# RG-LRU stage: seven early and three late modulation pieces loaded into arena columns that are free at that time

## What was changed

Twelve places for pieces are listed where six were. Pieces 0 to 2 keep theirs; pieces 3 to 6 go to columns 4096 to 8192, which the stage writes later; pieces 7 to 20 use the three old places; pieces 21, 22 and 23 go to columns 0 to 3072, which the stage has read by then. SyncE issues pieces 0 to 4 together, 5 and 6 with the next two units, and 21 to 23 at unit 11, after waits for the last reads of those columns; ScalarE no longer issues any of the first 24. ScalarE gets a wait for the use of piece 6 before it writes columns 6144 to 8192.

```diff
--- before.py
+++ after.py
@@ -149,7 +149,7 @@
     pieces, taken = {}, {}
     sums = {2: [(2, 0)], 5: [(2, 1)], 6: [(3, 0)], 7: [(3, 1)], 11: [(4, 0)]}
     loads = {}
-    for n, h in zip(range(NB, 21), (4, 4, 4, 5, 6, 7, 8, 9, 9, 9, 10, 10, 10, 10, 10, 11, 11, 11)):
+    for n, h in zip(range(5, 24), (3, 4, 6, 7, 8, 9, 9, 9, 10, 10, 10, 10, 10, 11, 11, 11, 11, 11, 11)):
         loads.setdefault(h, []).append(n)
 
 
@@ -205,10 +205,13 @@
 
 
         bgr = [AR[:, 8192 + 1024 * i:9216 + 1024 * i] for i in range(NB)] + [AR[:, 7168:8192], z[:, 0, :], z[:, 1, :]]
+        bgr += [AR[:, i:i + 1024] for i in (4096, 5120, 6144, 0, 1024, 2048)]
 
         def place(n):
 
-            return (n - 24) % 6 if 24 <= n < 72 else n % NB
+            if n < 24:
+                return (0, 1, 2, 6, 7, 8, 3)[n] if n < 7 else (n - 7) % NB if n < 21 else n - 12
+            return (n - 24) % 6 if n < 72 else n % NB
 
         def rows_of(n):
             return bgr[place(n)].rearrange("p (a b) -> p a b", a=2)
@@ -245,7 +248,7 @@
         s_ac, s_dv, s_po = sem("s_ac"), sem("s_dv"), sem("s_po")
         s_raw = [sem(f"s_raw{i}") for i in range(NR)]
         s_gb = [sem(f"s_gb{i}") for i in range(2)]
-        s_bg = [sem(f"s_bg{i}") for i in range(NB)]
+        s_bg = [sem(f"s_bg{i}") for i in range(len(bgr))]
         s_ba = [sem(f"s_ba{i}") for i in range(6)]
         s_pv, s_c0, s_c1, s_cm, s_adr, s_x, s_gl, s_out = (
             sem(f"s_{n}") for n in ("pv", "c0", "c1", "cm", "adr", "x", "gl", "out"))
@@ -1395,6 +1398,7 @@
                 q.wait_ge(*on("nsp"))
                 q.wait_ge(*now(s_ac))
                 sp4, nsp = small("sp4", 8), small("nsp8", 8)
+                q.wait_ge(*on("pieceused", 6))
                 for hf in range(2):
                     for c in range(4 * hf, 4 * hf + 4):
                         ac.activation(rg_aa[:, c, :], rg_rr[:, c, :], ACT.Exp, scale=nsp[:, c:c + 1]).then_inc(*up(s_ac))
@@ -1432,9 +1436,7 @@
                 result(2)
                 result(3)
                 warm(ACT.Sqrt)
-                load(21)
                 unit(h + 10)
-                load(22, 23)
                 unit(h + 11)
 
             def gla(n):
@@ -2535,9 +2537,13 @@
                 sp.dma_start(gb[r % 2][:, :], rows[r].broadcast_to([P, D])).then_inc(*up(s_gb[r % 2], ("row", r), by=16))
 
             def piece(n):
-                if n >= NB:
+                if last_in_place(n) is not None:
                     q.wait_ge(*on("pieceused", last_in_place(n)))
-                sp.dma_start(rows_of(n), A2[n, :, :, :]).then_inc(*up(s_bg[n % NB], ("piece", n), by=16))
+                if n in (21, 22):
+                    q.wait_ge(*on("gated", 3))
+                if n == 23:
+                    q.wait_ge(*on("rgroot", 0))
+                sp.dma_start(rows_of(n), A2[n, :, :, :]).then_inc(*up(s_bg[place(n)], ("piece", n), by=16))
 
 
             rows_at = {}
@@ -2559,7 +2565,7 @@
                         *up(s_x, ("x", 0, 0), ("x", 0, 1), by=16))
                     row(0)
                 if h == 2:
-                    for n in range(NB):
+                    for n in range(5):
                         piece(n)
                     row(1)
                 if h == FIRST[1]:
```

## What the kernel has to compute

```python
c_act = jax.nn.silu(c)
for i in range(DEPTH):
    mod = (c_act @ ada_w[i] + ada_b[i])[:, None, :]
    sh_m, sc_m, gt_m, sh_f, sc_f, gt_f = jnp.split(mod, 6, axis=-1)
    h = rmsnorm(x, norm_g[i, 0]) * (1.0 + sc_m) + sh_m
    y = rglru_mixer(h, ...)          # i = 0; a GLA mixer for i = 1
    x = x + gt_m * rmsnorm(y, norm_g[i, 1])
    h = rmsnorm(x, norm_g[i, 2]) * (1.0 + sc_f) + sh_f
    y = conv_ffn(h, ...)
    x = x + gt_f * rmsnorm(y, norm_g[i, 3])

def rglru_mixer(h, w_in, conv_w, conv_b, wa, ba, wx, bx, lam, w_out):
    gate_br, x_br = jnp.split(h @ w_in, 2, axis=-1)
    x_br = causal_dwconv(x_br, conv_w, conv_b)
    r, i_g = sigmoid(x_br @ wa + ba), sigmoid(x_br @ wx + bx)   # in 4 diagonal blocks
    a = jnp.exp(-RG_C * r * softplus(-lam))
    u = jnp.sqrt(1 - a * a) * (i_g * x_br)
    hs = scan(a, u)                  # h_t = a_t h_(t-1) + u_t
    return (gelu(gate_br) * hs) @ w_out
```

## The kernel as it stood

| what | value |
|---|---|
| time, median of 3 runs | 2731.41 us (2726.36 to 2732.51) |
| the profiled execution: its time | the profile gives its span, 2727.5 us |
| TensorE busy | 2651.0 us (97%) |
| VectorE busy | 1017.6 us (37%) |
| ScalarE busy | 1386.9 us (51%) |
| GpSimd busy | 1972.7 us (72%) |
| mean DMA rate | 191 GB/s |
| RG-LRU stage and the boundary behind it | about 48 to 147 us of the span |
| VectorE's idle time before L1774, released by a load of a piece, 45 to 220 us | 7.5 us in 3 waits |
| ScalarE's squares of the first token half's sum (L1198) | 131.80 to 132.83 us |

### One profiled run, no edit

How to read it: one execution, slowest core, us unless ns; L and a number is a source line. 1 busy time by engine, 2 the same in 40 slices (tenths; PEclk the granted TensorE clock), 3 DMA queues, 4 the chain that set the end, 5 groups by cost and what they waited for, 6 DMA issues and landing times.

```text
span 2727.5 us, 35975 instructions
## 1 busy us (share of the span) xinstructions
PE 2651.0 (97%) x15016; PEld 2269.8 (83%) x15016; DVE 1017.6 (37%) x1695; ACT 1386.9 (51%) x1666; POOL 1972.7 (72%) x432
## 2 busy tenths in 40 slices
PE   6999989999999999999999999999999999999998
PEld 4889977899888778888888888888888888877887
DVE  6868867543212452121124311212441121244312
ACT  3754544555544555454454544544544454445543
POOL 3767764787887738878875688887658878774885
PEclk8999989999999999999999999999999999999999
DMA  8869843555554526546553455554425555443553
GB/s 331 309 230 353 311 157 108 191 213 182 200 193 175 181 88 223 188 170 216 186 197 137 160 186 194 192 192 177 155 111 199 192 193 192 179 179 115 194 192 108
DMA packets 80390, 521.78 MB, mean 191 GB/s; under 512 B 8908, under 2 KB 9292, under 8 KB 24420
## 3 DMA queue, kind: packets, MB, share of 16 engines
q1 hardware_dynamic: 72884, 492.72, 49.9%
q10 hardware_dynamic: 7344, 26.74, 2.5%
HBM read 518.38 MB, written 1.05 MB: 190 GB/s over the span
## 4 chain that ended last, share of the span: by engine, by line
PE 89%; DVE 6%; ACT 2%; DMA 1%; issue 0%; POOL 0%; SPq 0%; DVEq 0%; ACTq 0%
PE acc L555 17%; PE acc L594 17%; PE mb L532 11%; PE cb L532 11%; PE cb L507 10%; PE cb L534 6%; PE mb L534 6%; PE mb L647 2%; PE acc L872 1%; DVE hT L1875 1%; PE acc L507 1%; PE cb L833 1%; PE mb L857 1%; PE cb L647 1%; ACT whi L1184 1%; DMA raw<-in_w 1%
## 5 line engine op out<-in xcount | busy, mean ns | idle before, releaser
L2512 POOL TENSOR_TENSOR wlo<-raw,whi 128x2048 fp32r<-128x2048 f32 x428 | 1972.5, 4621 | 731.4 <-ACT whi L1184 667.3
L1184 ACT ACTIVATE whi<-raw 128x2048 fp32r<-128x2048 f32 x428 | 818.4, 1915 | 582.5 <-PE cb L532 251.3
L555 PE MATMUL acc<-whi,ARR 128*128 128x512 f32 x1312 | 366.5, 391 | 0.0
L532 PE MATMUL cb<-hT,whi 128*128 128x512 f32 x1280 | 335.4, 393 | 0.0
L532 PE MATMUL mb<-hT,whi 128*128 128x512 f32 x1280 | 334.1, 393 | 0.1
L555 PEld LDWEIGHTS acc<-whi,ARR 128*128 128x128 f32 x1312 | 245.6, 188 | 53.0 <-issue 2.9
L507 PE MATMUL cb<-hT,whi 128*128 128x256 f32 x1536 | 281.1, 285 | 0.0
L594 PE MATMUL acc<-whi,hT 128*128 128x512 f32 x960 | 270.8, 390 | 8.7 <-DVE hT L1875 7.4
L532 PEld LDWEIGHTS mb<-hT,whi 128*128 128x128 f32 x1280 | 230.2, 189 | 43.9 <-issue 3.1
L532 PEld LDWEIGHTS cb<-hT,whi 128*128 128x128 f32 x1280 | 229.6, 189 | 40.5
L1944 DVE TENSOR_TENSOR cb<-cb,AR 128x512 f32<-128x512 f32 x80 | 56.0, 700 | 552.8 <-ACT AR L1192 552.7
(11 more groups left out here) (332 smaller groups left out, 3367.6 us busy)
## 6 DMA issues: line engine op xcount, KB each, us to landing
raw<-in_w SPq DMA_DIRECT2D x436, 1024.0 KB, 4.8
AR<-in_a ACTq DMA_DIRECT2D x35, 512.0 KB, 6.2
AR<-in_a SPq DMA_DIRECT2D x29, 512.0 KB, 5.7
z<-in_a ACTq DMA_DIRECT2D x16, 512.0 KB, 6.8
gb<-in_lng SPq DMA_DIRECT2D x12, 512.0 KB, 5.7
gb<-in_lnb SPq DMA_DIRECT2D x12, 512.0 KB, 6.5
gb<-in_normg SPq DMA_DIRECT2D x8, 512.0 KB, 7.6
x<-in_x SPq DMA_DIRECT2D x1, 1024.0 KB, 8.4
```

Source lines behind the costliest of these rows:

```text
L532: ins = pe.matmul(to[j], wh[:, w], hT[:, k, :], start=k == 0, stop=k == 7)
L555: ins = pe.matmul(acc[:, 2 * t + c, 0:c1 - c0], xs[y], a[:, kk * width + c0:kk * width + c1], start=first and kk == 0 and m == 0, stop=las ...
L1184: ac.activation(whi[i % NH][:, :], raw[u % NR][:, :], ACT.Copy).then_inc(*up(s_hi, ("hi", i)))
L2512: po.tensor_tensor(wlo[i % NH][:, :], raw[(i + NADA) % NR][:, :], whi[i % NH][:, :].bitcast(F32), ALU.subtract).then_inc(*up(s_lo, ("lo", i)))
```

## Measured

The edit hardly moved the run time (-0.14%).

| | before | after |
|---|---|---|
| time, median of 20 runs each | 2730.52 us (2726.36 to 2734.29) | 2726.61 us (2724.26 to 2730.20) |
| ratio after/before | | 0.9986, 95% interval 0.9980 to 0.9992 |
| span of the profiled execution | 2727.5 us | 2723.8 us |
| TensorE idle ahead of the second part of the gates | 1.67 us | 0.39 us |
| TensorE idle ahead of the sum of vector 4's first half | 0.31 us | 2.47 us |

The kernel is 3.9 us faster, 0.14%. Most of it is won in the first 150 us: the first matmul of the FFN starts 2.99 us sooner, SyncE's load of a `gb` row at 348.45 us of the span before is at 345.36 us after (3.09 us sooner), and the one at 2554.67 us is at 2550.86 us (3.81 us sooner). The 0.7 us in between come little by little, over 2200 us in which the two programs are the same; no run shows what they are due to.

A forecast was written before the change was run, and what follows sets the result against it. In the first 150 us in-order VectorE, idle for pieces not landed, was taken to set the pace. End 5.0 plus start 1.7 us made 6.7 us: 2731.4 - 6.7 = 2724.7 us, between 2720 and 2731 us.

The forecast's parts named there:

- VectorE's waits for pieces set the pace, and go with the new places: First 150 us: in-order VectorE idles for pieces not landed; waits of 3.27, 3.89 and 0.32 us go.
- the start brings 1.7 us: Start of stage: piece 3's 3.27 us wait goes; TensorE's 1.67 us idle before the gates bounds the gain, 1.7 us.
- the end brings 5 us: End of stage: waits for pieces 22 and 23 go, norm starts some 4.2 us sooner; 5 us on the path.
- slow matmuls behind the 4.03 us wait go as well: End of stage: besides its 4.0 us wait, TensorE gains about 1 to 1.5 us of slow matmuls.
- a gain before 165 us reaches the end: From 165 us TensorE is busy all of the time, so a microsecond won earlier should reach the end.
- The strongest way to the other side: SyncE's waits and 1.5 MB more transfers delay weight units 12 and 13; about 2 us slower, 2733 us; slower had 0.06.

The follow-up runs named there:

- the early places alone: Against the kernel before: only the seven early places; pieces 21 to 23 loaded by ScalarE into the three old places as before. 2728.78 us, ratio 0.9996.
- the late places alone: Against the kernel before: only the three late places, for pieces 21 to 23; pieces 0 to 20 loaded as before. 2728.1 us, ratio 0.9992.

## Afterwards

### Why the prediction held, and which of its terms did not

The kernel became 3.9 us faster, 2726.61 us; 6.7 us and 2724.7 us were forecast. The outcome that was held likeliest, faster by over 0.2% (0.6), did not come; 0.14% lies within 0.2%, which had 0.34. The range of 2720 to 2731 us held, but it reached almost to the time before, so that it says little for the sum. The main cause of the gain is the waits that were removed: 3.89 and 0.32 us of VectorE for the last two pieces at the end of the stage, and 3.27 us for the fourth piece at its start. How the gain divides between the two is not clear of noise: with the early places alone the kernel was 0.95 us under the kernel before, with the late places alone 1.6 us, and both intervals include no change. That the late places do gain is shown where their loads stand better, at 6.6 us. The main cause that it is not larger is where the three late loads stand: their 1.5 MB lie in SyncE's queue ahead of the weights of units 12 and 13, the last that the stage needs. With those three loads behind both weight loads and nothing else changed, the kernel took 2724.07 us, 6.6 us under the kernel before; with their bytes nearly all left out it took 2723.82 us, 5.9 us under it.

- That VectorE's waits for pieces set the pace, and go with the new places: right. None of those for pieces 3, 22 and 23 is left, and TensorE's 4.03 us wait for the second half of vector 4, the FFN's scale, is gone.
- That the start brings 1.7 us, bounded by TensorE's idle time ahead of the gates: right in kind, a little high. The idle time fell from 1.67 to 0.39 us, 1.28 us. The convolution could start only 1.85 us sooner (57.92 for 59.77 us), since ScalarE, which prepares its input, now waits 3.04 us for the weights of unit 3. With the early places alone the median was 0.95 us under the kernel before, inside the noise of that comparison.
- That the end brings 5 us: this is the term that failed. Between ScalarE's copy of the second gelu unit and the first matmul of the FFN the changed kernel won 45.99 - 44.14 = 1.85 us. The step took the square that the norm needs as fixed near 133 us, and gave the weights of the last units no term. The square starts at 134.62 us instead of 131.80 us. ScalarE waited 3.29 us for unit 12's weights and 0.55 us for unit 13's; unit 13's decide, as they landed only at 119.19 us, 8.82 us after their issue. So the copies of the last two results came late, with them VectorE's next work, and TensorE stood 2.47 us ahead of the sum of vector 4's first half. With the late loads behind units 12 and 13, unit 13's load took 7.37 us, that wait was 0.40 us, and the stretch took 41.37 us. That is 4.62 us less than before, so most of the 5 us was there, and the order of the loads gave 2.8 us of it back: 1.4 us until TensorE began that sum, and 1.4 us behind it, where the changed kernel's clock had fallen and the other's had not. The kernel before had a fall of the clock in the same stretch too. A kernel with the old late places, in which the clock did not fall, took 43.95 us for it, so a part of the 4.62 us is the clock's.
- That slow matmuls behind the 4.03 us wait go as well: right for that wait, but behind the new wait of 2.47 us the matmuls were slow again. The thirty matmuls of the output product behind it took 7.96 us, with the late loads behind units 12 and 13 6.81 us. The granted clock was 0.74 at 124 to 130 us in the changed kernel and 1.00 in the other. These rows of the two kernels:

```profile
124.00:130.00 6.00, 3.62 (x8) 2.39 (x9) 5.54 (x8) 3.25 (x2) 6.00 (x2) 0.74 0.68 218
```

```profile
124.00:130.00 6.00, 5.60 (x24) 4.01 (x23) 5.54 (x8) 1.99 (x2) 5.27 (x2) 1.00 0.73 267
```

  The columns are the stretch, its length, busy us and instructions of TensorE's matmuls, its weight loads, VectorE, ScalarE and GpSimd, then granted clock, DMA share and GB/s. 8 matmuls started in the first stretch and 24 in the second.
- That a gain before 165 us reaches the end, as TensorE is busy from there on: it did reach the end, 2.99 us at the first matmul of the FFN are 3.09 us at 345 us and 3.81 us at 2551 us of the span. The reason given holds for less than was said. TensorE was busy without a gap from 165 to 341 us in the kernel before, but idle for 20.6 us between 341 and 700 us, where the page's row of 40 slices has its sixth slice at eight tenths.
- The strongest way to the other side, that 1.5 MB more ahead of units 12 and 13 hold back TensorE: this mechanism acted, and was sized wrongly both ways. As a rival it was to cost more than the whole gain; in the sum it had no term. It cost 2.8 us. The 4.4 us of transfer named for it are 4.6 us at the 340 GB/s it used, as three pieces are 1.57 million bytes; unit 13's load took only 8.82 - 7.37 = 1.45 us longer for them.

It is the bytes and not SyncE's time. With the late loads cut to 8 of 512 columns, SyncE issued unit 12 at 106.89 us, as late as in the changed kernel (107.00 us), and ScalarE's wait for it was 0.42 us. A wait for unit 13 stays also without those bytes ahead of it: 2.12 us there, 1.69 us with the late loads behind both units, 2.01 us with the early places alone, against 0.43 us before. Its load took 6.87 to 7.52 us in these three, against 5.3 us before; why is not known. And it is not one unit: with the late loads between units 12 and 13 the kernel took 2727.1 us, as the changed one, and the wait was at unit 13, 4.13 us. The Trainium skill, "DMA: Bandwidth & Descriptors", section "Issuing engines are not separate DMA queues", says that transfers started by ScalarE and SyncE run on the same 16 DMA engines and interleave; by that, moving these loads from one queue to the other is no gain in itself, apart from the time that a queue spends on issuing. No run here shows it, as none moves a load to the other queue and keeps its time. What the runs do show is the place in SyncE's queue, which gained or gave back 2.8 us.

### What to carry to other kernels

Before a load is put forward, look at what will lie behind it in the queue, and at when that is needed: a free buffer says only when a load may start, not when it should. Where several loads compete in a full stretch, order them by when their data is used; here three pieces needed at 130 us were ahead of weights needed at 114 to 120 us. When a wait is removed, the next of the same join (here the square, which needs TensorE and through it the weights) has to be followed back as well, with the new loads in it. And the longest new wait is not always the one that counts: with the late loads put just behind unit 12 its wait of 3.29 us was gone, and the kernel was no faster, as unit 13 decided.

### What the runs showed of the hardware

The DMA rate of this one core reached 421 GB/s between 112 and 118 us in the changed kernel, against 227 GB/s before, and 427 GB/s in the kernel with the late loads behind unit 12. Even so unit 12's 1 MB, issued at 107.00 us, was there only when ScalarE's wait ended at 116.7 us, 9.7 us later. The same load took 7.7 us in the kernel before, and the median for such a load over the whole kernel is 4.8 us.

TensorE's clock did not follow the length of a wait alone. Behind 4.03 us of idle time in the kernel before, the two matmuls of a sum took 2.04 us; behind 2.47 us in the changed kernel 1.60 us; behind 3.19 us with the early places alone 1.10 us, the figure at a granted clock of 1.00. These are single executions; how often the clock falls behind such a wait is not known. The Trainium skill, "TensorE: Matmul & The Clock Gate", section "What's actually happening", says that the lower clock is the default and activity releases it; the first matmuls of the stage fit that: at 45 to 50 us of the changed kernel, behind waits for VectorE, the granted clock was 0.50, the lower level of 1.2 GHz, and from 55 us, after steady matmuls, it was 1.00.

When the clock rises there also differs between executions. In the two windows below, of the changed kernel and then of the one with the late loads behind units 12 and 13, the programs up to that point are the same, and 38 against 25 matmuls started. The stage's first matmul is 0.29 us later in the second (49.14 against 48.85 us), and the second part of the gates 1.58 us (81.95 against 80.37 us). Such a difference alone moves a time by over a microsecond, near the size of the smaller effects here. A stretch between two later marks inside a trace leaves this one out, but not a fall of the clock within the stretch.

```profile
50.00:55.00 5.00, 5.00 (x38) 5.00 (x37) 4.65 (x7) 1.97 (x2) 5.00 (x2) 0.83 1.04 409
```

```profile
50.00:55.00 5.00, 5.00 (x25) 5.00 (x25) 4.64 (x7) 2.77 (x3) 5.00 (x2) 0.51 1.00 408
```
